# Two-layer attention and expert kernel: forget gates and modulation sums in column tiles, products of ones in TensorE's waits

## The diff under test

It does three things. The forget gates are formed with the gate columns as weights (eight columns in 32, the rest zero) and all 256 tokens as the moving side, in four column tiles that each take two of the eight row chunks; VectorE copies the result, and behind the second projection item two products with a 0/1 matrix add the four tiles and turn them back. VectorE does the first head group's norm ahead of the forget gates' arithmetic. In the second layer four products with 32 columns of ones, in column tiles, add VectorE's sums at step 12; VectorE copies the result as for the other groups, and the shared path with 32 small records makes the columns at step 14; the last of VectorE's sums no longer reorders its output. And products of ones over 256 columns, whose results nobody reads, are issued ahead of waits: at the start of both layers, at step 13 of the first layer's attention, and between the two parts of the last quad.

```diff
-SECOND_PART_AT = 14
-SECOND_COLS_AT = (15, 13)
-PARTS = ({FIRST: 1, GATE1: 3, SECOND: 4, GATE2: 6}, {FIRST: 7, GATE2: 9})
+SECOND_PART_AT = (14, 12)
+SECOND_COLS_AT = (15, 14)
+ADD_SUMS_AT = 12
+IDLE_STEP = 13
+PARTS = ({FIRST: 1, GATE1: 3, SECOND: 4, GATE2: 6}, {FIRST: 7, SECOND: 8, GATE2: 10})
 # TensorE
+    def keep_clock(b, n):
+        for i in range(n):
+            pe.matmul(bank[b][:, 0:T], m.ones[:, 0:P], m.ones[:, :], start=True, stop=True, skip_group_check=True)
+
+    def add_sums():
+        pe.wait_ge(s["cols_summed"], 1)
+        pe.wait_ge(s["proj_copied"], TT * IN_UNITS * 2)
+        out = bank[mod_bank(SECOND)]
+        for j in range(4):
+            i, half = divmod(j, 2)
+            last = pe.matmul(out[32 * j:32 * j + 32, :], m.ones[:, 0:32], m.cols_sum[i][:, half * COL:(half + 1) * COL],
+                             start=True, stop=True, skip_group_check=True, tile_position=(0, 32 * j))
+        last.then_inc(s["sums_added"], 1)
     def mod_cols(l, group):
-        if l == 1 and group == SECOND:
-            pe.wait_ge(s["cols_summed"], 1)
-            pe.wait_ge(s["proj_copied"], TT * IN_UNITS * (l + 1))
-            for k in range(KC):
-                for i in range(2):
-                    last = pe.matmul(b[:, 2 * k + i:2 * k + i + 1], m.cols_by_chunk[i][:, k * P:(k + 1) * P], m.ones[:, 0:1],
-                                     start=True, stop=True, skip_group_check=True)
-            last.then_inc(s["cols_made"], 1)
-            return
     def forget_gates():
         pe.wait_ge(m.got["small"], 16 * SMALL_LOADS)
+        for k in range(KC):
+            j = k % 4
+            last = pe.matmul(bank[7][32 * j:32 * j + 32, P:P + T], m.f_wide[:, k, :], m.hT[:, k, :],
+                             start=(k < 4), stop=(k >= 4), skip_group_check=True, tile_position=(0, 32 * j))
+        last.then_inc(s["f_turned"], 1)
+
+    def forget_turns():
+        pe.wait_ge(s["f_copied"], 1)
+        pe.wait_ge(s["f_pick_ready"], 1)
         for t in range(TT):
-            for k in range(KC):
-                last = pe.matmul(bank[7][:, 8 * t:8 * t + 8], m.hT[:, k, t * P:(t + 1) * P], m.f_w[:, k, :],
-                                 start=(k == 0), stop=(k == KC - 1))
+            last = pe.matmul(bank[7][:, 8 * t:8 * t + 8], m.f_part[:, t * P:(t + 1) * P], m.f_pick, start=True, stop=True)
         last.then_inc(s["f_out"], 1)
 # project_early: behind item 1
+            if l == 0 and i == 1:
+                forget_turns()
 # attend, ahead of the step's transposes
+            if l == 0 and step == IDLE_STEP:
+                pe.wait_ge(s["pT_copied"], w)
+                keep_clock(2, 4)
...
+            if l == 1 and step == ADD_SUMS_AT:
+                add_sums()
             if step == SECOND_COLS_AT[l]:
                 mod_cols(l, SECOND)
 # quad_of_experts, last quad of a layer
             if halves and c % 2 == 0:
+                if c:
+                    keep_clock(3, 9)
                 landed(8 + c)
                 landed(9 + c)
 # start of the program and of each layer
     pe.wait_ge(s["consts"], CONSTS)
+    keep_clock(2, 4)
     pe.wait_ge(s["c_ready"], 1)
     for l in range(DEPTH):
         for e in range(3):
             mod_products(l, FIRST, e)
+            if e == 1 or l == 0 and e == 0:
+                keep_clock(2, 3 + e)
         turn_tokens(2 * l)
         mod_products(l, FIRST, 3)
+        keep_clock(2, 1)
         mod_cols(l, FIRST)
+        keep_clock(2, 5)
 # VectorE: mod_part, sum_mods, the first layer
-        wait_dense(dve, m, l, MOD_AT[l][group][-1])
+        if l == 1 and group == SECOND:
+            dve.wait_ge(s["sums_added"], 1)
+        else:
+            wait_dense(dve, m, l, MOD_AT[l][group][-1])
...
-            elif group == SECOND and k == KC - 1:
-                out = m.cols_by_chunk[i % 2].rearrange("p (k q) -> p k q", k=KC)
-                ins = stt(out, w.rearrange("p (q k) -> p k q", k=KC), c, total.rearrange("p (q k) -> p k q", k=KC),
-                          ALU.mult, ALU.add)
...
+    def copy_forget():
+        dve.wait_ge(s["f_turned"], 1)
+        dve.tensor_copy(m.f_part, bank[7][:, P:P + T]).then_inc(s["f_copied"], 1)
...
             break_stick(step)
+            if step == SECOND_PART_AT[1]:
+                mod_part(1, SECOND)
             if step == O_READY_AT[1]:
                 copy_out(0)
...
+            copy_forget()
+            norm_qk(0)
             forget()
-            for i in range(4):
+            for i in range(1, 4):
                 norm_qk(i)
```

More of the change, by code:

```diff
@@ L214, in allocate @@
     m.cols_sum = [m.alone[:, D:2 * D], m.alone[:, 2 * D:3 * D]]
-    m.cols_by_chunk = [m.alone[:, 3 * D:4 * D], m.alone[:, D:2 * D]]
     m.tokens = sb("tokens", [P, TT * D + KC * T])
@@ L248, in allocate @@
     m.head_g = m.region[:, 6 * D + COL + 128:6 * D + COL + 384].rearrange("p (i e) -> p i e", i=4)
-    m.f_w = m.region[:, 6 * D + COL + 384:6 * D + COL + 448].rearrange("p (k h) -> p k h", k=KC)
+    m.f_wide = m.region[:, 7 * D - 64:7 * D + 192].rearrange("p (k h) -> p k h", k=KC)
+    m.f_pick = m.region[:, 7 * D + 192:7 * D + 200]
     m.raw = [m.work[:, i * COL:(i + 1) * COL] for i in range(2)]
@@ L288, in allocate @@
     m.log_f2 = m.h[:, 1, T:2 * T].rearrange("p (t h) -> p t h", t=TT)
+    m.f_part = m.h[:, 1, 2 * T:3 * T]
     m.sq_sum = sb("sq_sum", [P, 8])
@@ L321, in allocate @@
     m.pool_step = sem("pool_step")
-    names = """consts eps_ready gate_b_clear rows_ready c_act_done c_ready part_ready gates_summed cols_summed cols_made cols_ready row_made row_ready
+    names = """consts eps_ready gate_b_clear f_clear f_pick_ready f_turned f_copied rows_ready c_act_done c_ready part_ready gates_summed cols_summed sums_added cols_made cols_ready row_made row_ready
         rstd_done h0_ready h1_ready hT_turned hT_dve hT_act
@@ L502, in program_pool @@
     pool.memset(m.ones[:, :], 1.0).then_inc(done, 1)
+    pool.memset(m.f_wide[:, :, :], 0.0).then_inc(m.s["f_clear"], 1)
     pool.memset(m.gate_b[:, :], 0.0).then_inc(m.s["gate_b_clear"], 1)
@@ L528, in program_pool @@
             pool.wait_ge(step, 11)
+    pool.memset(m.f_pick, 0.0).then_inc(step, 1)
+    for b in range(4):
+        pool.wait_ge(step, 12 + b)
+        mask(m.f_pick, [[-1, 8]], 1, ALU.not_equal, 1.0, base=-32 * b).then_inc(step if b < 3 else m.s["f_pick_ready"], 1)
     pool.wait_ge(m.s["hT_turned"], TT)
@@ L532, in program_pool @@
     pool.memset(m.log_f2, 0.0).then_inc(m.s["rows_ready"], 1)
-    pool.wait_ge(step, 12)
+    pool.wait_ge(step, 16)
     for b in range(2):
@@ L536, in program_pool @@
             step if b == 0 else m.s["rows_ready"], 1)
-        pool.wait_ge(step, 13)
+        pool.wait_ge(step, 17)
     pool.wait_ge(m.s["sc_moved"], NHH)
     pool.memset(m.carry[:, :], 1.0).then_inc(step, 1)
-    pool.wait_ge(step, 14)
+    pool.wait_ge(step, 18)
     for lo, base in ((0, -1), (P, P - 1), (2 * P, -1)):
@@ L575, in small_loads @@
     w_in = a["ev_w_in"][0].rearrange("(p k) n -> p k n", k=KC)
-    sp.dma_start(m.f_w[:, :, :], w_in[:, :, IN_UNITS * COL:IN_UNITS * COL + 8]).then_inc(got, 16)
+    sp.wait_ge(m.s["f_clear"], 1)
+    sp.dma_start(m.f_wide[:, :, 0:8], w_in[:, :, IN_UNITS * COL:IN_UNITS * COL + 8]).then_inc(got, 16)
 def router_loads(eng, m, a):
@@ L1200, in project_early @@
             copy_item(l, i)
-            if l == 0 and i == 0:
+            if l == 0 and i == 1:
                 act.wait_ge(s["f_abs"], 1)
@@ L1568, in attend_even @@
             soften(step)
-            if step == SECOND_PART_AT:
+            if step == SECOND_PART_AT[0]:
                 mod_part(0, SECOND)
```

## What the kernel has to compute

```python
c_act = silu(c)
for l in range(2):
    mod = c_act @ mod_w[l] + mod_b[l]              # 1024 x 6144
    shift1, scale1, gate1, shift2, scale2, gate2 = split(mod, 6)
    h = rms_norm(x, norm1_g[l]) * (1 + scale1) + shift1
    mix = diff_fox_mixer(h, ...) if l == 0 else stick_breaking_mixer(h, ...)
    x = x + gate1 * mix
    h = rms_norm(x, norm2_g[l]) * (1 + scale2) + shift2
    x = x + gate2 * hier_moe(h, ...)               # 32 experts: w1, w3 1024 x 512, w2 512 x 1024

def diff_fox_mixer(h, ...):
    proj = h @ w_in                                # 1024 x 3080; the last 8 columns are the forget gates
    ...
    log_f = log_sigmoid(fb + b_f)
    cum_f = cumsum(log_f, axis=tokens)             # enters the scores of 8 of the heads
```

## The kernel as it stood

| what | before |
|---|---|
| median of 3 runs | 1314.98 us |
| profiled execution, own time | 1314.45 us |
| its span | 1312.7 us |
| TensorE's mean granted clock (share of full) | 0.858 |
| PE busy | 922.8 us (70%) |
| DVE busy | 292.4 us (22%) |
| ACT busy | 204.0 us (16%) |
| HBM read | 488.25 MB, 373 GB/s over the span |
| chain that ended last: DMA / PE / DVE | 51% / 41% / 2% |

### Profiler output for the unedited kernel

One profiled execution on the slowest core, in us unless ns is written; L12 is line 12 of the kernel. 1 busy time (PEld: TensorE's weight loads), 2 busy tenths in 40 slices (PEclk: granted clock), 3 DMA queues, 4 the chain that ended last, 5 costly groups with the idle time before them and its releaser, 6 DMA issues.

```text
span 1312.7 us, 13507 instructions
## 1 busy us (share of the span) xinstructions
PE 922.8 (70%) x5568; PEld 428.8 (33%) x5568; DVE 292.4 (22%) x596; ACT 204.0 (16%) x423; POOL 30.7 (2%) x89
## 2 busy tenths in 40 slices
PE   4999899556564737566779899976374665656485
PEld 1444555122221212122237666532121222213131
DVE  1535544011010101011026766421010110101011
ACT  2223324010110001000110453320010101010000
POOL 3000000000000000000000122000000000000000
PEclk9999998787788868688989998997786877877898
DMA  9984738899999999999999933599999999999995
GB/s 358 378 277 192 290 128 351 374 428 426 430 430 426 429 428 428 429 426 428 421 411 409 398 126 128 227 388 428 429 427 429 430 427 429 429 427 427 428 424 230
DMA packets 67575, 489.97 MB, mean 373 GB/s; under 512 B 18241, under 2 KB 18369, under 8 KB 37577
## 3 DMA queue, kind: packets, MB, share of 16 engines
q1 hardware_dynamic: 66832, 488.25, 89.8%
q10 hardware_dynamic: 696, 1.07, 0.2%
HBM read 488.25 MB, written 1.05 MB: 373 GB/s over the span
## 4 chain that ended last, share of the span: by engine, by line
DMA 51%; PE 41%; DVE 2%; SPq 2%; issue 1%; ACT 1%; DVEq 0%; ACTq 0%
DMA tokens<-in_moe_w_dram 45%; PE bank L927 12%; PE bank L688 8%; PE bank L956 5%; PE bank L840 4%; DMA ring<-in_mod_w_dram 4%; PE bank L728 4%; DMA ring<-in_moe_w_dram 2%; SPq L430 2%; PE bank L640 2%; DMA ring<-in_od_w_in_dram 1%; PE bank L780 1%; PE bank L796 1%; PE bank L896 1%; PE bank L675 1%
## 5 line engine op out<-in xcount | busy, mean ns | idle before, releaser
L927 PE MATMUL bank<-ring,region 128*32 128x512 f32 x1472 | 259.7, 666 | 168.2 <-DMA tokens<-in_moe_w_dram 83.4
L956 PE MATMUL bank<-ring,region 128*32 128x512 f32 x832 | 149.7, 748 | 149.2 <-DMA ring<-in_moe_w_dram 95.9
L927 PEld LDWEIGHTS bank<-ring,region 128*32 128x32 f32 x1472 | 69.0, 121 | 344.2 <-issue 279.3
L927 PE MATMUL bank<-work,region 128*32 128x512 f32 x256 | 130.5, 669 | 0.0
L927 PE MATMUL bank<-tokens,region 128*32 128x512 f32 x256 | 130.4, 669 | 0.0
L956 PEld LDWEIGHTS bank<-ring,region 128*32 128x32 f32 x832 | 39.2, 134 | 247.5 <-issue 211.8
L688 PE MATMUL bank<-ring,tokens 128*128 128x512 f32 x256 | 115.5, 603 | 2.7 <-ACT tokens L1127 2.7
L1751 DVE TENSOR_TENSOR region<-region,bank 128x512 f32<-128x512 f32 x16 | 11.0, 688 | 435.7 <-PE bank L927 435.7
L1758 DVE TENSOR_TENSOR region<-bank,region 128x512 f32<-128x512 f32 x32 | 20.6, 686 | 289.5 <-PE bank L956 289.5
L1127 ACT ACTIVATE region<-bank,shift,scale 128x128 f32<-128x128 f32 x64 | 24.1, 457 | 382.4 <-PE bank L914 382.4
L914 PE MATMUL bank<-region,h 128*128 128x128 f32 x512 | 63.4, 285 | 8.6 <-issue 7.8
(11 more groups left out here) (239 smaller groups left out, 906.8 us busy)
## 6 DMA issues: line engine op xcount, KB each, us to landing
ring<-in_moe_w_dram SPq DMA_DIRECT2D x144, 2048.0 KB, 19.4
ring<-in_mod_w_dram SPq DMA_DIRECT2D x23, 2048.0 KB, 14.7
work<-in_moe_w_dram SPq DMA_DIRECT2D x22, 2048.0 KB, 24.1
tokens<-in_moe_w_dram SPq DMA_DIRECT2D x22, 2048.0 KB, 28.5
ring<-in_ev_w_in_dram SPq DMA_DIRECT2D x6, 2048.0 KB, 19.5
ring<-in_od_w_in_dram SPq DMA_DIRECT2D x6, 2048.0 KB, 19.4
alone<-in_moe_w_dram SPq DMA_DIRECT2D x2, 2048.0 KB, 9.8
ring<-in_ev_w_out_dram SPq DMA_DIRECT2D x2, 2048.0 KB, 7.8
```

The lines of the kernel that those rows point to most:

```text
L927: last = pe.matmul(bank[which][32 * j:32 * j + 32, :], m.seated[:, k, 32 * j:32 * j + 32], weights(4 * which + j, k * FE), start=(k == 0), ...
L956: last = pe.matmul(bank[half][32 * j:32 * j + 32, :], m.hidT[:, c, 32 * j:32 * j + 32], w, start=(c == 0), stop=(c == FC - 1), skip_group_ ...
```

## On the chip

New time over old: 0.9958, so close to no change.

The changed kernel takes 1311.6 us (median of 20 runs, the kernel before 1317.64 us beside it): a ratio of 0.9958, 95% interval 0.9945 to 0.9971. By the ratio that is 5.5 us of 1315 (the medians lie 6.0 us apart), less than the 9 us forecast. The profiled execution took 1307.35 us and lies at the fast edge of those runs; its span is 1305.6 us against 1312.7 us, the mean granted clock 0.869 against 0.858, PE busy 930.3 us against 922.8 us (the products of ones are in it).

What follows compares the result with a forecast made beforehand. Weight transfers bound the experts; PE and short PE-DVE-ACT chains bound attention and the stretches ahead, where savings arrive nearly one for one. Terms 1.7 + 2.3 + 2.5 + 2.5 + 1.3 = 10.3 us, 9 kept: 1306 us, between 1302 and 1311.

Steps and rivals of the forecast that it cites:

- First projection item: First layer's start: five products of ones in the 2.65 us wait hold the clock, saving 1.7 us of 8.81.
- Forget gates: First layer's start: eight products at about 0.9 us and two turning products at some 0.45 replace 3.63 us, saving 2.3.
- Second layer's sums: Second layer's attention: column products replace 32 one-column records of 4.37 us; 2.5 us saved, mostly from the clock.
- Starts of the second layer and the wait at step 13 of the first layer's attention: Products of ones at these places were to give about 2.5 us together, by analogy.
- Step 13: First layer's attention: the wait there shares about 2.5 us, by analogy, with the second layer's starts.
- End: Last 32 records, 6.14 us: nine products of ones fill about 4 us of a 7.62 us wait, saving 1.3 of 2.5.
- the forecast's strongest way to the other side: Ones at half clock overrun their waits and restore nothing, added copy delays VectorE: 1319 us; chance of slower 0.03.

## Review

### Why the forecast had the right sign and too large a gain

The forecast was 9 us less, 1306 us, faster by over 0.5%; the ratio measured was 0.9958 (0.9945 to 0.9971), 5.5 us. The 1306 us were counted from the 1314.98 us of three runs, where twenty gave 1317.64: of the 5.6 us between forecast and result, 2.7 are this starting point and 3.0 the smaller gain.

**The main cause of the outcome is the forget gates.** With the new gates alone the kernel took 1310.09 us at a ratio of 0.9941 (0.992 to 0.9963); with the changed kernel's gates put back to the old ones and all else kept it took 1316.65 us at 1.0005 (0.9988 to 1.0022). So the products of ones and the second layer's sums together bring nothing that can be measured. In the traces they win at the start (with the new gates) and at the end, and lose in between. **What the forecast lacks is the second layer's attention:** it counted 2.5 us for the sums there and part of another 2.5 us for the layer's start, and the stretch from the first layer's to the second layer's expert products became 1.7 us longer (640.8 us against 639.1).

Step by step, against what the forecast counted:

- *First projection item, 1.7 us: right in size, but not on its own.* The products of ones ahead of it brought it from 8.81 to 7.11 us; with the new gates alone it had taken 9.81. With the old gates behind it the ones also gave 7.10 us, and the second item then rose from 7.11 to 8.58 us; from the first item's start to the second's end it was 19.2 us with or without the ones.
- *Forget gates, 2.3 us: their own cost nearly right, their effect too small.* 3.47 us of the chain of waits became 1.00 and 0.44, so 2.0 us. The forecast priced the products alone. With the old gates, 16 products with a full weight load each and eight moving columns, the next projection item took 7.11, 8.58 and 9.44 us in three profiled executions; with the new ones it took 7.13 us in all five. In the second of the three the clock fell from 1.00 to 0.93 over the gates and was 0.83 over the next item, although TensorE showed no idle time; in the first, the kernel before, it stood at 1.00 over both. What decides between them is not shown.
- *Second layer's sums, 2.5 us: failed.* The forecast saw that TensorE would wait for VectorE's copies and still counted a gain from the clock. The steps are bound by the chain ACT, VectorE, TensorE. From the scores of step 12 of the attention to the second output product it was 20.3 us before and 19.9 us in the changed kernel's profile; over four profiled executions with the old sums it was 20.3, 21.9, 18.6 and 18.6 (mean 19.8), over four with the new ones 19.9, 22.1, 22.7 and 23.3 (mean 22.0). TensorE's freed time became idle time: it stood still for about 1.5 us of that stretch with the old sums and for 4.5 to 5.3 us with the new ones. Its granted clock gained nothing, 0.69 to 0.82 with the old and 0.70 to 0.83 with the new. With VectorE's copies taken ahead of step 12's stick-breaking the wait for them went, and one of 4.22 us for the stick-breaking took its place.
- *Starts of the second layer and the wait at step 13 of the first layer's attention, 2.5 us "by analogy": failed.* The forecast took it that what TensorE saves arrives at the end nearly one for one. It does where TensorE's progress starts the transfers: in four executions whose expert products in the first layer began anywhere from 220.31 to 229.94 us, the first half of item 6 of the second layer's projection (its seventh of twelve) was done 509.0 to 509.2 us behind that start. From the first layer's experts to item 6 the transfers run at 387 to 429 GB/s without a pause, and that item's weights come when the queue brings them: in the kernel before TensorE met them with a wait of 0.18 us. The ones at the second layer's start brought TensorE there sooner, to a wait of 2.52 us; the clock then fell to 0.66 and the half item took 5.41 us in place of 3.72. It was done at 511.1 us, and at 509.9 us with these ones (and those in the first layer's last quad) taken out of the changed kernel. So at this mark the expected gain became a loss of about 2 us. That the loss reaches the end is not shown: with them taken out the kernel took 1312.84 us, 0.997 (0.9951 to 0.9989), which is not faster.
- *Step 13* is part of the same term: the ones stand behind the wait for ACT's copy of the attention weights, which is the very wait they were to fill. Where they took 1.99 us, the expert start came no sooner for them. Where they ran at half clock, 3.64 us, as in two of four profiled executions, they cost 1.6 us more; there the forecast's strongest way to the other side, ones that last twice as long, came true.
- *End, 1.3 of 2.5 us: under-sized.* The ones between the two parts of the last quad brought the last 32 records from 6.14 to 3.64 us. From the first product on the last weights to the end it is 12.0 to 12.1 us in all profiled executions with the ones there, and 14.5 and 13.4 us without, so 1.3 to 2.5 us. By time alone it can't be seen: with only these ones added the ratio was 0.9995 (0.9971 to 1.0018).

The profiles show two further gains that the forecast did not have, of 1.3 us each. The first lies between the first layer's attention and its experts, where no changed instruction stands; most of it is in the four products that place the tokens, which took 4.20 us, 5.08 before. Over all eight profiled executions they took 4.12 to 4.31 us in the four with the ones at step 13 and the second layer's new sums, and 5.04 to 5.31 us in the four without. The second is the landing of the last weights behind the second layer's expert start: the products on them began at 432.3 to 432.5 us in the five executions with the new gates and at 433.6 to 434.3 us in the three with the old ones. So the two may belong to parts of the change and not to chance; that is not shown, and by what way is open.

Open, too, is the size of the gates' gain: the traces show 2.0 us of products, up to 2.3 us of a slower second item and up to 1.0 us of slower gates in some executions, 2.0 to 5.3 us together, and the 1.3 us at the end if they belong to the gates, where the interval of the gates alone says 4.9 to 10.5 us. VectorE's new order, the first group's norm ahead of the gates' arithmetic, is part of that run and was not tried by itself.

The Trainium skill, "TensorE: Matmul & The Clock Gate", section "What's actually happening", warns that the number of slow products at a start is not fixed and differs between runs of one kernel. The traces show the like at the first projection: the same instructions took 19.25 us and 23.4 us (33.26 to 56.62) from the first item's start to the second's end.

"TensorEngine Tiling (Array Packing)" in the Trainium skill, section "When to Use Tiling", advises swapping the sides of a product whose moving side is 32 wide, so that four column tiles can work at once. The trace agrees for eight columns, padded to 32: 3.63 us became 1.07 and 0.51 us.

### What to carry to other kernels

Ahead of a place where TensorE meets a full transfer queue, speed won nothing here, and arriving early showed twice in the trace, as a wait of 2.52 us and as 1.7 us more in the half item behind it; read the wait ahead of the next weights before filling gaps. Products with a few moving columns and a full weight load can be dear beyond their own duration: turning the sides round took 2.0 us off these products and, together with VectorE's new order, 4.9 us or more off the kernel. Fillers belong ahead of the wait that they are to bridge, not behind it, and a wait's owner (here VectorE's chain) must be known before work is moved out of its way. And read several executions before counting on terms of 1 or 2 us: the same instructions differed by 4.1 us.

### What the runs showed of the hardware

The clock fell while TensorE showed no idle time: with the old gates behind a full-clock first item, TensorE was busy for 3.60 of 3.60 us in both products and weight loads at a granted clock of 0.93, and then had 0.83 in the 8.4 us behind them. It need not fall there: in the kernel before the same products had 1.00 at 3.00 of 3.00 us busy. It held at 1.00 over a wait of 3.29 us that followed 4.15 us of products of ones (3.64 us for the next 32 records), and was 0.66 behind the 2.52 us wait of item 6 in the second layer; the length of the wait alone doesn't tell which.
